# RWKV-7 block on eight cores: the head of the state-only turns reordered, next chunk's sums and decay products in halves

### What is the reference?

```python
def step(s, inp):
    r_t, w_t, k_t, v_t, kk_t, a_t = inp
    sa = jnp.einsum('bhvk,bhk->bhv', s, -kk_t)
    s = (s * w_t[:, :, None, :]
         + sa[..., None] * (kk_t * a_t)[:, :, None, :]
         + v_t[..., None] * k_t[:, :, None, :])
    return s, jnp.einsum('bhvk,bhk->bhv', s, r_t)
...
log_w = -jax.nn.softplus(-(decay_bias + jnp.tanh(xw) @ w_decay_up)) - 0.5
a = jax.nn.sigmoid(iclr_bias + xa @ w_iclr_up)
kk = heads(k * k_k)
kk = kk / jnp.maximum(jnp.sqrt(jnp.sum(kk * kk, axis=-1, keepdims=True)), 1e-12)
k = k * (1.0 + (a - 1.0) * k_a)
```

### Which lines change?

On ScalarE the copy that turned the tanh into `ic` is gone; VectorE takes `(tanh + 1) * kn` and then `-0.5 * ... * em`. `al` comes ahead of `be` on VectorE. The three additions that end the inverse move from the end of a turn to the head of the next, behind `be`. TensorE forms the masked products of the first two head groups ahead of the transposes of the values; the transposes of `be` come ahead of the third group of `t2` transposes. `us` is copied by VectorE, not ScalarE. The state products move into level 0, the state's update to level 1. The next chunk's key sums come in halves at level 3, its decay products in halves at level 4; the tanh on them follows level 4, and the clock-keeping and rate products wait for it.

```diff
@@ -708,6 +706,7 @@
 
         levels = lambda n: range(6) if n == P else range(2)
         joins = lambda l: l == 5
+        INVERSE_ORDER = (2, 0, 1)
         correction = lambda g, n: bank(pC, g, n) if g < 2 else bank(pB, 1, n)
...
@@ -957,13 +956,15 @@
                     act.activation(cut(ket[:, u], n), halves(key_bank(t), n), ACT.Copy).then_inc(S["kets"], 1)
                     if q >= 0 and full(t):
                         take(q, n2, 0, "x", "xs")
-                    act.wait_ge(S["bet"], done(t))
-                    act.activation(cut(bet[:, u], n), halves(pC, n), ACT.Copy).then_inc(S["bets"], 1)
-                    if q >= 0:
-                        take(q, n2, 1, "u", "us")
+                    if full(t):
+                        keep_rows(t, u, n)
+                        if q >= 0:
+                            take(q, n2, 1, "u", "us")
                     if outputs:
                         squares(q, n2)
                     for g in range(3):
+                        if g == 2 and not full(t):
+                            keep_rows(t, u, n)
                         act.wait_ge(S["t2"], done(3 * t + g))
                         act.activation(t16[0:n, 4 * g:4 * g + 4, 0:n], bank16(g, n), ACT.Copy).then_inc(S["t2s"], 1)
                     for l in levels(n):
@@ -979,7 +980,7 @@
                             finish(q, n2, pD)
                         if l == 2 and t < NT:
                             head_in(t + 1)
-                        if l == 3 and t < NT and early(t):
+                        if l == 4 and t < NT and early(t):
                             head_decay(t + 1)
                     if t < NT:
                         if not early(t):
@@ -993,6 +994,10 @@
                     finish(q, n2, pC)
                 act.drain().then_inc(turn["act"], 1)
 
+            def keep_rows(t, u, n):
+                act.wait_ge(S["bet"], done(t))
+                act.activation(cut(bet[:, u], n), halves(pC, n), ACT.Copy).then_inc(S["bets"], 1)
+
...
@@ -1080,16 +1083,19 @@
                     if full(t):
                         dve.wait_ge(S["tg"], done(fx(t)))
                         dve.tensor_scalar(sg[:, u, 0:n], sg[:, u, 0:n], 0.5, 0.5, ALU.mult, ALU.add).then_inc(S["sgm"], 1)
+                    dve.wait_ge(S["kn"], done(t))
+                    dve.wait_ge(S["tha"], done(t))
+                    dve.scalar_tensor_tensor(be[:, :, 0:n], ic[:, :, 0:n], 1.0, kn[:, :, 0:n], ALU.add, ALU.mult).then_inc(S["bt"], 1)
                     dve.wait_ge(S["ep"], done(t))
+                    dve.tensor_tensor(tok(ar[:, u, :, 0], n), tok(kn, n), seg(ep[:, u], n, 0), ALU.mult).then_inc(S["al"], 1)
+                    dve.wait_ge(S["bt"], done(t))
+                    dve.wait_ge(S["em"], done(t))
+                    dve.scalar_tensor_tensor(tok(be, n), tok(be, n), -0.5, seg(em[:, u], n, 1), ALU.mult, ALU.mult).then_inc(S["be"], 1)
                     if full(t):
                         dve.tensor_tensor(tok(ar[:, u, :, 1], n), tok(fm[:, 0:RB], n), seg(ep[:, u], n, 1), ALU.mult).then_inc(S["re"], 1)
-                    dve.wait_ge(S["kn"], done(t))
-                    dve.wait_ge(S["ic"], done(t))
-                    dve.scalar_tensor_tensor(be[:, :, 0:n], ic[:, :, 0:n], -1.0, kn[:, :, 0:n], ALU.mult, ALU.mult).then_inc(S["bt"], 1)
-                    dve.wait_ge(S["bt"], done(t))
-                    dve.wait_ge(S["em"], done(t))
-                    dve.tensor_tensor(tok(be, n), tok(be, n), seg(em[:, u], n, 1), ALU.mult).then_inc(S["be"], 1)
-                    dve.tensor_tensor(tok(ar[:, u, :, 0], n), tok(kn, n), seg(ep[:, u], n, 0), ALU.mult).then_inc(S["al"], 1)
+                    elif two:
+                        for g in INVERSE_ORDER:
+                            inverse(q, g, n2)
...
+                if n and two and not full(t):
+                    dve.wait_ge(S["u"], done(q))
+                    dve.tensor_copy(xu[0:n2, 1].rearrange("p (b c d) -> p c b d", c=2, d=HD), of_heads(pD, n2)).then_inc(S["us"], 1)
...
+                        if l == (0 if full(t) else 1) and two and not outputs:
                             take_state(q, u2, n2)
                         if outputs:
                             meanwhile(q, n2, l, n)
                         if l == (3 if n == P else 1):
                             scale_state(t, u)
-                        if l == 4 and t < NT and early(t):
-                            head(t + 1)
+                        if l == 3 and t < NT and early(t):
+                            sums_kept(t + 1)
                     if t < NT and early(t):
+                        decays(t + 1)
                         inverse_norms(t + 1)
                     for g in range(3):
                         hs = slice(4 * g, 4 * g + 4)
@@ -1163,14 +1173,14 @@
                         dve.wait_ge(S["nr"], done(3 * t + g))
                         dve.tensor_tensor(x16[0:n, hs, 0:n], bank(pB, g % 2, n), idb, ALU.add).then_inc(S["rr"], 1)
                         if g == 0 and t < NT and not early(t):
-                            head(t + 1)
+                            decays(t + 1)
+                            sums_kept(t + 1)
                             inverse_norms(t + 1)
-                    for g in range(3):
-                        hs = slice(4 * g, 4 * g + 4)
-                        if g == 0 and t < NT:
-                            unit_keys(t + 1)
-                        dve.wait_ge(S["nt"], done(3 * t + g))
-                        dve.tensor_tensor(tt[0:n, u, hs, 0:n], tt16[0:n, hs, 0:n], correction(g, n), ALU.add).then_inc(S["ttf"], 1)
+                    if t < NT:
+                        unit_keys(t + 1)
+                    if full(t + 1):
+                        for g in INVERSE_ORDER:
+                            inverse(t, g, n)
...
-            def head(t):
+            def inverse(t, g, n):
+
+                hs = slice(4 * g, 4 * g + 4)
+                dve.wait_ge(S["nt"], done(3 * t + g))
+                dve.tensor_tensor(tt[0:n, t % 2, hs, 0:n], tt16[0:n, hs, 0:n], correction(g, n), ALU.add).then_inc(S["ttf"], 1)
+
+            def decays(t):
                 n = size(t)
                 dve.wait_ge(S["tz"], done(t))
                 dve.tensor_scalar(ld[0:n], ld[0:n], LOGW / 2, LOGW / 2, ALU.mult, ALU.add).then_inc(S["ld"], 1)
+
+            def sums_kept(t):
+                n = size(t)
+                dve.wait_ge(S["ss"], done(t))
                 dve.tensor_scalar(rn[0:n, 0], pD[0:n, 0, 384:384 + H], 1e-24, None, ALU.max).then_inc(S["ssc"], 1)
...
@@ tensor, body @@
+                elif n:
+                    pe.wait_ge(S["be"], done(t))
+                    pe.wait_ge(S["al"], done(t))
+                    masked_keys(t, u, 0)
+                    pe.wait_ge(S["ttf"], done(3 * t - 3))
+                    pe.wait_ge(S["rr"], done(3 * t - 1))
+                    masked_keys(t, u, 2)
+                    values(t, n)
+                    pe.wait_ge(S["am"], done(step0(t) + 1))
+                    masked_keys(t, u, 4)
+                    pe.wait_ge(S["vts"], done(t))
+                    turn6(lambda b: blk(pC, b, P, P, n), lambda b: ke[:, b, 0:n], n, "ket", True)
+                    if two:
+                        solve(q, u2, n2)
...
                     for g in range(3):
+                        if g == 2 and not full(t):
+                            pe.wait_ge(S["kets"], done(t))
+                            turn6(lambda b: blk(pC, b, P, P, n), lambda b: be[:, b, 0:n], n, "bet", True)
+                            pe.wait_ge(S["am"], done(step0(t) + steps(t) - 1))
+                            pe.wait_ge(S["bets"], done(t))
...
+                            if two and not full(t) and (l, g) == (0, 2):
+                                states(q, u2, n2)
...
-                            if t < NT and (l, g) == ((3, 1) if early(t) else (5, 0)):
-                                head_sums(t + 1)
+                            if t < NT and early(t) and l == 3 and g < 2:
+                                key_sums(t + 1, range(3 * g, 3 * g + 3))
+                            if t < NT and early(t) and l == 4 and g < 2:
+                                decay_rates(t + 1, (g,))
                             if t < NT and early(t) and l == 5 and g < 2:
-                                pe.wait_ge(S["ssc"], done(t + 1))
+                                pe.wait_ge(S["tz"], done(t + 1))
                                 keep_clock(pD, 4 - 2 * g)
...
+            def masked_keys(t, u, h0):
+
+                for w, keys in enumerate((be, ke)):
+                    if w == 1:
+                        pe.wait_ge(S["ke"], done(t))
+                    for i in range(2):
+                        b = h0 // 2 * 2 + i
+                        for h, p in places(h0, P):
+                            mm = pe.matmul(p[:, (2 * w + i) * P:(2 * w + i + 1) * P], keys[q_(h), b], ar[q_(h), u, b, 0], start=True, stop=True)
```

(88 more changed lines are left out.)

2 lines of the change are left out of this document (removed), and 2 rows, old and new, of the table S.

### What did one profiled run look like?

One profiled execution on the slowest core, in us unless ns is written; L12 is line 12 of the kernel. 1 busy time (PEld: TensorE's weight loads), 2 busy tenths in 40 slices (PEclk: granted clock), 3 DMA queues, 4 the chain that ended last, 5 costly groups with the idle time before them and its releaser, 6 DMA issues. The chain is left out here.

```text
span 1542.6 us, 34025 instructions; the slowest of 8 cores (1527.4 to 1542.6 us)
## 1 busy us (share of the span) xinstructions
PE 1336.7 (87%) x14149; PEld 1213.4 (79%) x14149; DVE 999.8 (65%) x1987; ACT 670.7 (43%) x1268; POOL 408.2 (26%) x315
## 2 busy tenths in 40 slices
PE   6899999999968888888888888888887779899996
PEld 5889999999857767767767676776666659799996
DVE  4566455689147778777777777777766337677742
ACT  4201110133236656655666556566425215454531
POOL 1100000067312343433233434333343420200001
PEclk9999999999979999999999999999987759899998
DMA  5512321247320000000000000010000047265640
GB/s 166 167 61 98 112 69 52 75 128 199 99 84 13 12 24 24 24 24 24 24 9 17 24 24 24 24 36 18 23 8 1 8 133 233 83 207 181 210 167 29
DMA packets 81447, 113.33 MB, mean 73 GB/s; under 512 B 13520, under 2 KB 64976, under 8 KB 81296
## 3 DMA queue, kind: packets, MB, share of 16 engines
q1 hardware_dynamic: 81296, 111.16, 23.5%
HBM read 92.53 MB, written 18.61 MB: 72 GB/s over the span
## 5 line engine op out<-in xcount | busy, mean ns | idle before, releaser
L1145 DVE TENSOR_TENSOR b_x<-b_pB,f_space 128x512 f16<-128x512 f32 (+1 forms) x246 | 157.6, 672 | 60.8 <-PE b_pB L1507 60.2
L63 PE MATMUL a_pp<-a_xh,a_wh 128*128 128x280 f32 (+1 forms) x512 | 163.0, 318 | 5.9 <-DVE a_raw L457 4.3
L64 PE MATMUL a_pp<-a_xl,a_wh 128*128 128x280 f32 (+1 forms) x512 | 161.2, 315 | 0.0
L65 PE MATMUL a_pp<-a_xh,a_wl 128*128 128x280 f32 (+1 forms) x512 | 161.1, 315 | 0.0
L1767 DVE TENSOR_TENSOR c_wl<-k_masked,c_wh 128x1024 fp32r<-128x1024 f32 (+1 forms) x76 | 99.3, 1308 | 41.3 <-ACT c_wh L1724 39.3
L1507 PE MATMUL b_pB<-b_t,b_ph 128*128 128x128 f16 (+1 forms) x984 | 95.1, 220 | 35.5 <-DVE b_x L1145 11.1
L1724 ACT ACTIVATE c_wh<-k_masked 128x1024 fp32r<-128x1024 f32 (+1 forms) x76 | 85.6, 1128 | 80.9 <-PE c_pb L65 33.0
L63 PE MATMUL a_pp<-f_xh,a_wh 128*128 128x384 f32 (+1 forms) x312 | 102.8, 330 | 20.1 <-DVE a_wl L228 19.8
L1507 PEld LDWEIGHTS b_pB<-b_t,b_ph 128*128 128x128 f16 (+1 forms) x984 | 59.6, 97 | 66.3 <-ACT b_t L973 28.0
L973 ACT ACTIVATE b_t<-b_pA 128x512 f16<-128x512 f32 (+1 forms) x147 | 80.8, 549 | 60.7 <-PE b_pA L1519 57.3
L63 PEld LDWEIGHTS a_pp<-a_xh,a_wh 128*128 128x128 f32 x512 | 99.0, 193 | 7.4 <-POOL a_wl L228 4.8
(11 more groups left out here) (326 smaller groups left out, 3940.0 us busy)
## 6 DMA issues: line engine op xcount, KB each, us to landing
k_masked<-in_w_ffn_in SPq DMA_DIRECT2D x44, 512.0 KB, 3.4
a_wraw<-in_w_in SPq DMA_DIRECT2D x38, 512.0 KB, 4.8
f_space<-s_fm SPq DMA_DIRECT2D x14, 832.0 KB, 5.1
k_masked<-in_w_ffn_out SPq DMA_DIRECT2D x16, 704.0 KB, 4.4
s_fm<-a_out SPq DMA_DIRECT2D x52, 192.0 KB, 1.9
f_space<-in_xT SPq DMA_DIRECT2D x16, 384.0 KB, 6.9
s_fm<-a_out SPq DMA_DIRECT2D x33, 128.0 KB, 1.8
k_masked<-in_w_branch SPq DMA_DIRECT2D x8, 512.0 KB, 5.5
```

The lines of the kernel that those rows point to most:

```text
L63: pe.matmul(out, lhs[0], rhs[0], start=first, stop=False)
L64: pe.matmul(out, lhs[0], rhs[1], start=False, stop=False)
L65: return pe.matmul(out, lhs[1], rhs[0], start=False, stop=last)
L1145: dve.tensor_tensor(x16[0:n, hs, 0:n], bank(pB, g % 2, n), lb, ALU.mult).then_inc(S["xm"], 1)
```

### How fast was the old version?

| | before |
|---|---|
| median of 3 runs | 1549.37 us (1548.68 to 1566.56) |
| span of the profiled execution, slowest core | 1542.6 us |
| spans of the 8 cores | 1527.4 to 1542.6 us |
| PE, PEld busy | 1336.7 us (87%), 1213.4 us (79%) |
| DVE busy | 999.8 us (65%) |
| ACT busy | 670.7 us (43%) |
| POOL busy | 408.2 us (26%) |

### What was expected?

A chain over TensorE, VectorE and ScalarE was taken to set the pace of twelve linked turns. 3.0 - 1.2 + 1.0 - 0.8 = 2.0 us a turn, 24 us in all, gave 1526 us, range 1508 to 1546.

### Did it help?

The kernel now needs 0.94% more time.

| | before | after |
|---|---|---|
| median | 1549.11 us | 1563.30 us |
| ratio of the runs | | 1.0094 (95%: 1.0079 to 1.0109) |
| span of the profiled execution, slowest core | 1542.6 us | 1563.3 us |
| unit keys of chunk 0 to those of chunk 16, mean of 8 cores | 761.9 us | 778.2 us |
| of this: stretch 0 | 58.8 us | 56.6 us |

The change made the kernel slower by 0.94%, about 14 us. A stretch is the time from the unit keys of one chunk (the second `unit_keys` step on VectorE) to those of the next; the stretches are read off the traces of all eight cores. The profiled executions differ by 16.3 us between the two ends: 8.2 us of them in stretch 2 alone, 8.2 us in stretches 3 to 13 together, 1.2 us in stretch 1 and 1.0 us in the two full ones, with 2.2 us gained in stretch 0.

The account below looks back on a forecast made before the run.

Parts of the forecast that it names:

- VectorE goes without a pause from the unit keys through masking: Head of a linked turn: VectorE's idle gap is filled, so masking begins 2.5 to 3.5 us sooner, counted as 3.0.
- The state's products in level 0 cost 1.2 us: Level 0: the new state's products leave masking's shadow and little slack hides them; 1.2 us a turn charged.
- Splitting the sums and decay products gains 1.0 us: Levels 3 and 4: in halves at four places instead of one block, the levels hide some; 1.0 us gained.
- The late tanh holds level 5 back by 0.8 us: Level 5: clock-keeping products wait for the tanh after level 4 and push the second group; 0.8 us lost.
- GpSimd's key squares stand behind the later state update, and the sums wait: Level 3: strongest way to the other side; 2.3 us lost a turn would end near 1553 us, no faster.

### Why the prediction missed

The kernel was forecast 24 us faster, at 1526 us (1508 to 1546), and became 14 us slower, 1563.3 against 1549.1 us. A turn handles one chunk of 128 tokens. It opens with the unit keys, forms the scaled keys on VectorE and GpSimd (the head), masks their products, and inverts a matrix in six levels, 0 to 5, each in three groups; twelve such turns are linked without a barrier. Two things made the kernel slower, of about equal weight. One turn, the third (from the unit keys of chunk 2 to those of chunk 3), grew from 45.2 to 53.3 us on the mean of eight cores; with GpSimd's one-time zeroing moved to the turn's end it took 45.4 again and the kernel's ratio to the old one fell from 1.0094 to 1.0050. And every later linked turn grew by 0.7 us on average (44.36 to 45.10; 1.14 at full clock, that is where TensorE's granted clock was 1.00 throughout), because the head gained 0.3 us where 3.0 were counted on, too little to pay for the state's products.

- **"VectorE goes without a pause from the unit keys through masking", so masking begins 3.0 us sooner: this step failed, by the 3.0 us.** The pause did go: at full clock VectorE now works up to masking without a gap. But masking began 0.3 us sooner at full clock, and 0.7 on the mean of all turns. Over twelve turns the missing 2.7 us are 32 of the 38 us between forecast and outcome. First, the pause was smaller than the 2.35 us read from one turn: that turn had TensorE at its lower clock just there, and at full clock the pause was 1.43 us. Second, and this is the main cause, the work grew into it, as two products were held by GpSimd instead of one. One product had been read as held beside GpSimd, at 2.27 us; nothing was put down for the others, which took 0.95 us each. It is a queue: a VectorE product with two inputs in SBUF that starts while GpSimd's product runs ends 0.8 us after GpSimd's does. The old order met GpSimd once, as VectorE's additions, which read PSUM, stood beside GpSimd's first product and kept to 0.64 us each; the new order put a product of VectorE beside each of GpSimd's two, and they took 2.17 and 2.38 us. With GpSimd's two products cut to a sixth, both fell to 0.95 us, masking began 2.5 us sooner and a turn at full clock fell from 44.8 to 42.3 us. That is 2.8 us ahead of the old kernel at masking, near the 3.0 forecast: the forecast had counted on a head free of GpSimd. In the old order the same cut brought masking forward by 1.3 us: so the new order is 1.5 us ahead at masking with GpSimd cut and 0.3 with it whole. The Trainium skill, SBUF — State Buffer, Who interferes with whom, says that a VectorE instruction with two SBUF inputs contends with a GpSimd instruction that reads SBUF, that the shared pair of ports is an exclusive lock, and that the order of issue decides who blocks. The trace agrees: in 264 pairs of the two kernels VectorE's product ends 0.80 to 0.83 us after GpSimd's.
- **The state's products in level 0 cost 1.2 us: right, a little small.** With five sixths of them left out a turn at full clock was 1.2 us shorter, which makes about 1.4 for all; from level 0 to the end of level 3 the turn lost 1.4 us against the old one.
- **Splitting the sums and decay products gains 1.0 us: right in kind, too small.** Laid side by side from their unit keys on, a turn at full clock was 1.13 us behind the old one at the end of level 3 and 0.49 ahead at the end of level 4: 1.6 us gained.
- **The late tanh holds level 5 back by 0.8 us: right in kind, too small.** From there to the last copy behind level 5 it fell from 0.49 ahead to 1.13 behind: 1.6 us lost. With sums and decay products in one block again the turn took the same 44.8 us: the two cancel. Without the clock-keeping products level 5 was 1.7 us shorter, but one turn in three ran at granted clock 0.86 to 0.89 and took 47.0 to 47.6 us, and the kernel gained nothing.
- **"GpSimd's key squares stand behind the later state update, and the sums wait": named as the way to the other side, and it came about, in one turn.** In an ordinary turn the squares now end just before the sums start (712.32 and 712.53 us in one turn), without a wait. In the third turn the zeroing of 5.25 us stands between, behind a state's scaling that starts 4.1 us later than before, and TensorE idled 4.87 us where it had idled 1.1. After it the granted clock was at its lower level, 1.2 GHz: the half of the key sums took 1.44 us instead of 0.78, and the turn's mean was 0.90. The forecast priced this wait for all turns alike and did not look for the one turn with something extra on GpSimd.
- **No term for the clock.** Before, every other turn ran at granted clock 0.96 and took 45.0 us, the rest at 1.00 and 43.7; the forecast's 44.5 us a turn (44.4, from like to like) is the mean of the two. This is 0.65 us a turn that no chain of waits shows. After the change the mean turn lies about 0.3 us above the one at full clock, so the clock gave back about 0.4 of the 1.14 us; this part is read off the traces and was not tried by itself.

With the measured sizes the sum is 0.3 - 1.4 + 1.6 - 1.6 = -1.1 us at full clock, as measured, plus 8 us once. With the head free of GpSimd it is 2.8 - 1.4 + 1.6 - 1.6 = 1.4 us gained, and the turn at full clock of the kernel with GpSimd's products cut was 1.4 us shorter than the old one (42.3 against 43.7).

What stays open: why stretch 0, from the unit keys of chunk 0 to those of chunk 1, gained 2.2 us; how turns at 0.96 and 1.00 are dealt out; and why with GpSimd cut the old order ran at 1.00 in 88 of 88 turns and the new one in 25.

### What carries over to other kernels?

When an instruction of VectorE is twice as long in one place as in another, look at what GpSimd runs beside it: if it ends a fixed time after GpSimd's, reordering on VectorE only moves the wait to the next product with two SBUF inputs, and what has to change is when or whether GpSimd's product runs, or what stands beside it: additions that read PSUM kept their length there, so moving them away gave up a place that cost nothing (a kernel with them left there and the rest changed was not tried). When a pause is read off one turn as the gain to be had, read it at both levels of the clock: here it was 2.35 us at the lower one and 1.43 at the upper. When an update is moved later, follow every stream that stands behind it, and follow it in each turn that has a one-time job in that stream, not only in the typical turn. A part that trades an early block for a late wait should be summed to the end of the turn: here 1.6 us gained at level 4 were all given back by level 5.

### What did the runs show of the hardware?

- GpSimd queues behind VectorE as VectorE does behind GpSimd. The second key product on GpSimd took 1.63 us where it started just ahead of VectorE's product (the kernel without clock-keeping products) and 2.2 to 2.4 us where VectorE's product was running at its start; there it ended 1.48 to 1.60 us after VectorE's.
- Taking work off GpSimd sped VectorE up, and in the old order the clock rose with it: with GpSimd's products cut in the kernel before, turns 3 to 13 of all eight cores ran at granted clock 1.00 (mean 42.44 us), with TensorE busy for 36.6 of 42.4 us; before, it was busy for 36.61 of 43.70 us in turns at 1.00 and for 37.97 of 45.00 in turns at 0.96. In the new order the same cut left most turns at 0.92 to 0.96 (63 of 88). Why the one rises and the other does not was not found.
- Six products of zeros, 1.6 us of TensorE's time in a turn, kept the clock: without them turns of 47.6 us at 0.86 (TensorE busy for 40.52 us with six instructions fewer) came between turns of 44.2 us at 0.96, and none of the 88 ran at 1.00, where 30 did with them. The Trainium skill, TensorE: Matmul & The Clock Gate, Part 1, says that an idle TensorE falls to 1.2 GHz and a busy one is let up to 2.4 GHz. This agrees with the third turn after the change, where the key sums behind 4.87 us of idle time took 1.44 instead of 0.78 us.
